# A mixture-of-experts layer in one TensorE array: from 192 slots a pair of experts to 160, with the experts put in order on the chip

## The chip, the cores and the metric

The kernel runs on one core of a Trainium2 chip. The metric is the device time of one execution in microseconds. Everything is float32.

## The reference, cut to what matters

The program is two blocks of a model of width 1024 on 256 tokens: recurrent mixers, attention, a dense feed-forward, and two mixture-of-experts layers. The change touches the first of these, `moe_swiglu`, with 8 experts of hidden size 3584, of which each token takes two:

```
logits = h @ router_w + router_b
top_v, top_i = lax.top_k(logits, 2)
probs = softmax(top_v)
combine = sum(one_hot(top_i, 8) * probs)
for e in range(8):
    out += combine[:, e] * ((silu(h @ w1[e]) * (h @ w3[e])) @ w2[e])
```

256 tokens times 2 choices are 512 rows of work, spread unevenly over the 8 experts. The weights of the layer are 8 x 3 x 1024 x 3584 numbers, 352 MB, each used once.

## The kernel before, in words

All weights stand in DRAM in one stream of chunks of 128 x 2048 numbers (1 MB) in the order of use. The SyncE queue (`ask`, L461) brings them into a ring of 6 chunks; in the expert layers a second ring, `more`, gives 6 further places, in a piece of the arena that the mixers use at other times. Each request waits until TensorE has counted the chunk that stood in the place as used (`used`). For the first expert layer the first 12 chunks are asked for ahead: six by the ring's own loop, six by `load_more` from ScalarE's queue in `context_in`, long before the router has run.

The layer works on pairs of experts (0 and 1, 2 and 3, ...): 4 pairs of 7 blocks, a block being 512 of the 3584 hidden columns and 12 chunks. `gather` multiplies the tokens by a 0/1 selection so that each expert's rows lie together as columns of `xs`; a place for a row is called a slot. An expert has 64 slots of its own, and the pair shares 64 more, which go to the larger of the two, so a pair has 192. If some expert has more rows than slots, a flag is set and `overflow` computes the whole remainder densely; otherwise it is passed over.

The slots are the stationary operand, the weights the moving one. A stationary operand of 64 columns fills half of the 128 x 128 array, so two matmuls with different experts can lie in it side by side, one at columns 0 to 63 and one at 64 to 127. In `pe_block` a step k of an up projection has two such matmuls of 512 moving columns, the shared slots (with the weights of whichever expert is larger, picked by a register, `larger_of`) and the 64 slots of expert a; then the 64 slots of expert b with the 512 weight columns cut in two halves of 256, one half of the array each. There are 16 such steps in a block (two projections, eight k). The down projection has 4 steps (r, k) of two times the pair at 512 columns and one time two halves of 512.

Between them: ScalarE takes SiLU of the first up projection, VectorE multiplies it by the second (L2452 for the first 128 lines of slots, L2455 for the split ones), TensorE turns the product (L2405, L2411), ScalarE copies it out (L2443, L2446), and the down projection uses it. The order within TensorE's queue is the order of the code. TensorE signals `up_at` after the last 512-column matmul of the m = 1 projection, and then still has that half's split matmuls (four steps, 256 columns deep) to do before the turns.

At the end of a pair the next pair's tokens are gathered, and `scatter` adds the pair's outputs back by multiplying with the turned weighted selection (`turn_selection`, L2314).

Of the kernel before, what the change touches and what calls it, by code (L numbers as in the profile page):

```python
# [21 lines left out]
S = 256  # L22
# [16 lines left out]
RING = 6  # L39
# [20 lines left out]
for _name, _t in VEC_TILES:  # L60
# [12 lines left out]
                ("tri", 128), ("slots", 128)]  # L73
# [18 lines left out]
def constants():  # L92
# [31 lines left out]
    out["slots"] = np.broadcast_to(np.arange(128), (128, 128))  # L124
# [214 lines left out]
def build(nc, vec_in, const_in, late_in, stream_in, x_in, ctx_in, pos_in, fin_out, debug=None):  # L339
# [3 lines left out]
    with ctx:  # L343
# [20 lines left out]
        larger = sb("larger", [1, E1 // 2], I32)  # L364
        tiny = sb("tiny", [128, 64])
# [14 lines left out]
        again_in = [signal(f"chunks_in_again{n}") for n in range(2)]  # L380
        gain_at = signal("final_gain_in")
# [69 lines left out]

        @block.sync
        def _(sp):
# [1727 lines left out]

        def moe_shared(E, F, stream_at, combine, gate, aside):
# [19 lines left out]
            pos, tot = carve(B0 + 200, [2, E]), carve(B0 + 216, [2, E])  # L2202
            over_, mxc = carve(B0 + 240, [2, E]), carve(B0 + 280, [1])
            pick, cap, spill = carve(9760, [E]), carve(9770, [E]), carve(9780, [E])
            own, ownw = carve(9790, [2, E]), carve(9810, [2, E])

            picked = pick.rearrange("p (e j) -> p e j", j=2)
# [12 lines left out]

            def weights_of():

                for j in range(2):
                    cp(field(4 + j, P), of_pair(comb[:, :, 0:E], j)).then_inc(*dve_done.next())
                link(tt(ownw, comb[:, :, 0:E], over(pick, 2), ALU.mult))
                link(tt(field(3, P), of_pair(ownw, 0), of_pair(ownw, 1), ALU.add))

            def spilled():

                link(ts(cap, pick, float(SLOTS), float(SLOTS), ALU.mult, ALU.add))  # L2230
                link(tt(over_, pos, over(cap, 2), ALU.is_gt))
                link(tt(comb[:, :, 0:E], comb[:, :, 0:E], over_, ALU.mult))
                link(tt(spill, spill, cap, ALU.subtract))
                link(red(mxc, spill, AX.X, ALU.max))
                link(ts(mxc, mxc, 0.0, None, ALU.is_gt))
                link(cp(larger[0:1, :], picked[0:1, :, 1]))
# [10 lines left out]
            slots = C("slots")[:, 0:SLOTS]  # L2247

            def select(v, p, first):
# [16 lines left out]
            def select_weights(v, p, first):  # L2266
# [8 lines left out]
                for t in range(2):  # L2275
                    for u in range(3):
                        for d in range(1 + u // 2):
                            w_at = 64 * u + 64 * d
                            last = ts(selw[:, t, w_at:w_at + 64], slots,
                                      cur[:, 2 * u + t:2 * u + t + 1],  # L2280
                                      cur[:, 6 + 2 * u + t:7 + 2 * u + t], ALU.is_equal, ALU.mult)
                last.then_inc(selw_at.handle, 1)

            def gather(pe, p, first):
# [15 lines left out]
            def gathered_out(a, p):  # L2300
                for n in range(4):
                    a.wait_ge(gathered.handle, p * 4 + (at["gathered"] + n + 1))
                    act(xs[:, 2 * n:2 * n + 2, :],
                        bank[n][:, 0:384].rearrange("p (k s) -> p k s", k=2), ACT.Copy)\
# [17 lines left out]
            def scatter(pe, p):  # L2322
# [1385 lines left out]
```

## Time and profile before

| | |
|---|---|
| median of 3 runs | 2591.14 us (2589.96 to 2599.2) |
| profiled execution | 2587.38 us, its span 2585.6 us |
| TensorE matmul busy | 2419.4 us, 94% |
| VectorE, ScalarE busy | 21%, 17% |
| DMA over the whole span | 659.79 MB, 255 GB/s |
| mean granted TensorE clock | 0.971 |

The times of a row are from the start of the span. PE is TensorE's matmuls and PEld its weight loads, which run under them. A float32 matmul leaves two records on each, one for each of its two passes. A form such as 128*64 128x512 says: 128 rows and 64 columns of the array, 512 moving columns. A merged row of a timeline counts records and is named by the first form in it.

### The profile page before, as it was taken

What the parts mean: (1) busy time and instruction counts of PE and PEld (TensorE: products, weight loads), DVE (VectorE), ACT (ScalarE), POOL (GpSimd) and SP (SyncE); (2) the same over time, 40 slices, a digit from 0 to 9 for tenths busy, and PEclk for the clock granted to TensorE, in tenths of its full rate; (3) what the DMA queues carried; (4) which work ended last, traced back from release to release, by engine and by line L of the source; (5) the groups of instructions that cost most, each with busy time, mean ns of one, the idle gap of its engine ahead of it and who ended that gap; (6) DMA issues with size and microseconds to landing.
All of it is one profiled execution on the core that took longest, in us unless ns stands there. A gap on an engine that the chain in (4) does not pass through costs nothing.

```text
span 2585.6 us, 37599 instructions
## 1 busy us (share of the span) xinstructions
PE 2419.4 (94%) x15604; PEld 1518.9 (59%) x15605; DVE 552.1 (21%) x1176; ACT 429.9 (17%) x821; POOL 35.1 (1%) x28
## 2 busy tenths in 40 slices
PE   7998899999999888999999999999998897777998
PEld 5787778888787765444444444455445556564544
DVE  2234221001234333000100010010003314812222
ACT  2223211001133213001110110010002134221101
POOL 0001100000001100000000000000000000000000
PEclk9999999999999989999999999999999998889999
DMA  8335453443334564999899989989992112646996
GB/s 338 130 136 207 163 198 123 154 147 131 130 129 178 199 263 194 385 394 393 327 382 393 370 350 384 393 329 387 393 392 89 49 49 100 243 171 283 422 422 287
DMA packets 92010, 659.79 MB, mean 255 GB/s; under 512 B 10112, under 2 KB 11520, under 8 KB 12288
## 3 DMA queue, kind: packets, MB, share of 16 engines
q1 hardware_dynamic: 87840, 636.52, 63.1%
q10 hardware_dynamic: 4064, 21.67, 2.1%
q8 instruction: 88, 1.44, 0.2%
q14 instruction: 18, 0.15, 0.0%
HBM read 657.11 MB, written 1.05 MB: 255 GB/s over the span
## 4 chain that ended last, share of the span: by engine, by line
PE 89%; DVE 6%; ACT 3%; issue 2%; DMA 0%; DVEq 0%; ACTq 0%
PE bank L439 87%; PE bank L2405 1%; DVE arena L3525 1%; PE bank L2411 0%; DVE arena L720 0%; DMA hT<-pos_dram 0%; DVE arena L3469 0%; DVE xT L835 0%; PE bank L1139 0%; ACT L815 0%; ACT arena L812 0%; PE bank L1698 0%; ACT arena L815 0%; DVE arena L3496 0%; DVE arena L3364 0%
## 5 line engine op out<-in xcount | busy, mean ns | idle before, releaser
L439 PE MATMUL bank<-arena 64*64 64x64 f32 (+7 forms) x7472 | 846.8, 359 | 42.1 <-DVE arena L3525 12.9
L439 PEld LDWEIGHTS bank<-arena 64*64 64x64 f32 (+3 forms) x7472 | 479.3, 148 | 409.9 <-issue 328.8
L439 PE MATMUL bank<-hT,ring 128*128 128x256 f32 (+1 forms) x2432 | 591.7, 404 | 19.6 <-ACT hT L745 10.7
L439 PEld LDWEIGHTS bank<-hT,ring 128*128 128x128 f32 x2432 | 470.0, 194 | 129.2 <-issue 66.6
L439 PE MATMUL bank<-ring,arena 128*64 128x256 f32 (+3 forms) x3088 | 531.9, 501 | 5.9 <-DVE weight L2896 3.3
L439 PEld LDWEIGHTS bank<-ring,arena 128*64 128x64 f32 (+1 forms) x3088 | 231.4, 138 | 307.7 <-issue 266.4
L439 PE MATMUL bank<-arena,ring 128*128 128x256 f32 (+3 forms) x944 | 206.3, 380 | 1.6 <-issue 1.6
L439 PEld LDWEIGHTS bank<-arena,ring 128*128 128x128 f32 (+3 forms) x944 | 171.5, 184 | 34.0 <-issue 4.6
L2452 DVE TENSOR_TENSOR arena<-arena,bank 128x512 f32<-128x512 f32 x28 | 19.2, 687 | 758.6 <-PE bank L439 758.6
L439 PE MATMUL bank<-arena,const 128*128 128x256 f32 (+4 forms) x240 | 69.5, 442 | 34.4 <-ACT arena L698 10.8
L439 PE MATMUL bank<-ring,hT 128*32 128x512 f32 x576 | 78.3, 648 | 21.1 <-ACT hT L638 13.0
L2438 ACT ACT_TABLE_LOAD x21 | 26.9, 1283 | 337.2 <-PE bank L439 337.2
L439 PEld LDWEIGHTS bank<-arena,const 128*128 128x128 f32 (+1 forms) x240 | 47.8, 209 | 55.8 <-ACT arena L698 14.8
L2443 ACT ACTIVATE arena<-bank 128x256 f32<-128x256 f32 x56 | 18.4, 381 | 278.4 <-PE bank L2405 278.4
L1915 DVE TENSOR_TENSOR arena<-arena,bank 128x512 f32<-128x512 f32 x11 | 7.6, 687 | 208.3 <-PE bank L439 208.3
L947 ACT ACTIVATE arena<-bank 128x512 f32<-128x512 f32 x36 | 21.5, 597 | 182.6 <-PE bank L439 182.6
L439 PEld LDWEIGHTS bank<-ring,hT 128*32 128x32 f32 x576 | 16.1, 113 | 50.2 <-issue 39.3
L835 DVE SCALAR_TENSOR_TENSOR xT<-bank,mods,xT 128x256 f32<-128x256 f32 x56 | 23.4, 477 | 86.0 <-PE bank L439 86.0
L698 ACT ACTIVATE arena<-xT 128x256 f32<-128x256 f32 x48 | 16.8, 406 | 144.4 <-DVE tiny L718 80.6
L1906 ACT ACTIVATE arena<-bank 128x512 f32<-128x512 f32 x11 | 6.6, 598 | 200.4 <-PE bank L439 200.4
L835 DVE SCALAR_TENSOR_TENSOR xT<-bank,mod,xT 128x256 f32<-128x256 f32 x72 | 31.1, 479 | 29.8 <-PE bank L439 29.8
L2438 ACT ACTIVATE arena<-bank 128x512 f32<-128x512 f32 x28 | 16.7, 597 | 112.8 <-PE bank L439 112.6
(369 smaller groups left out, 1106.2 us busy)
## 6 DMA issues: line engine op xcount, KB each, us to landing
ring<-stream_dram SPq DMA_DIRECT2D x402, 1024.0 KB, 7.1
arena<-stream_dram SPq DMA_DIRECT2D x204, 1024.0 KB, 8.6
arena<-stream_dram ACTq DMA_DIRECT2D x12, 1024.0 KB, 13.7
arena<-late_dram ACTq DMA_DIRECT2D x1, 2432.0 KB, 8.3
const<-const_dram ACTq DMA_DIRECT2D x1, 1664.0 KB, 11.9
xT<-x_dram ACTq DMA_DIRECT2D x1, 1024.0 KB, 14.9
hT<-ctx_dram ACTq DMA_DIRECT2D x1, 1024.0 KB, 5.7
late<-late_dram ACTq DMA_DIRECT2D x1, 1024.0 KB, 7.6
```

Of the source, the lines that this page charges most:

```text
L439: return nc.tensor.matmul(out, lhsT, rhs, start=start, stop=stop)
L698: act(sq[:, k, :], src[:, k, :], ACT.Square).then_inc(*act_done.next())
L835: ins = stt(xT[:, 2 * n + f, :], b[:, f * S:f * S + S], gate[:, 2 * n + f:2 * n + f + 1], xT[:, 2 * n + f, :], ALU.mult, ALU.add)
L947: act(dst, b2[b], ACT.Sigmoid if m >= 14 else ACT.Copy).then_inc(*fed.next())
L1906: act(G1[:, g % 2, :], bank[2 * (g % 2)][:, :], ACT.Silu).then_inc(*silu_at.next())
L1915: tt(gT[:, g % 2, :], G1[:, g % 2, :], bank[2 * (g % 2) + 1][:, :], ALU.mult)\
L2405: last = turn(bank[(4, 0)[j // 2]][:, 128 * (j % 2):128 * (j % 2) + 128], hid[:, 128 * j:128 * j + 128], ident)
L2438: act(G, bank[0][:, :], ACT.Silu).then_inc(silu_at.handle, 1)
L2443: act(flat(hidT)[:, 256 * r:256 * r + 256], bank[(4, 0)[r]][:, 0:256], ACT.Copy)\
L2452: tt(hid[:, 0:512], G, bank[1][:, :], ALU.mult).then_inc(gated.handle, 1)
L3525: tt(to, halves(x, m)[part], to, ALU.mult).then_inc(*dve_done.next())
```

## The change

The two experts of a pair are no longer neighbours by number. After the router, VectorE counts the rows of each expert, ranks the experts, and pairs the one with most rows with the one with fewest, the second with the second last, and so on. The order goes to memory as the chunk number at which each expert's weights begin; SyncE loads these numbers into registers and asks for the chunks by them. The early requests for the layer's first 12 chunks are gone: SyncE waits for the order first (`order_at`), and `context_in` asks for none.

A pair now has 160 slots. The larger expert, now always a, has 64 slots at array columns 64 to 127 as before, in one tile, and 32 in a split group: four tiles of 32 columns, the same 32 slots in each, with a quarter of the weight columns each (128 for up, 256 for down). The smaller expert, b, has 32 slots at columns 32 to 63. The 32 slots at columns 0 to 31 are a's if it has at least 64 rows more than b, otherwise b's. So the places are 96 and 64, or 128 and 32.

A step of an up projection is now: b's tile of 32 and the chosen one's tile of 32, 512 columns each; a's tile of 64, 512 columns; the four quarter tiles, 128 columns each. They are issued in this order, and the quarters follow within each step k and not after four steps. In the down projection they follow after both k. `scatter` adds the split part with four row tiles of 32.

```diff
+        def first_chunk(eng, place):
+
+            return eng.value_load(order[0:1, place:place + 1], min_val=0, max_val=MOE1_CH - 12 * BLOCKS_1 // (E1 // 2) + 1)
+
...
-            with sp.Fori(1, FIRST_AT // RING + 1) as again:
+            with sp.Fori(1, FIRST_AT // RING) as again:
                 for n in range(RING):
                     ask(n, (again - 1) * RING + n + 1, again * RING + n)
 
-            with sp.Fori(1, BLOCKS_1) as i:
-                for n in range(2 * RING):
-                    ask(n, (i - 1) * 12 + (FIRST_AT + n + 1), i * 12 + (FIRST_AT + n))
+            sp.wait_ge(order_at.handle, 1)
+            blocks = BLOCKS_1 // (E1 // 2)
+            for p in range(E1 // 2):
+                first = [first_chunk(sp, 2 * p + j) for j in range(2)]
+                if p == 0:
+
+                    for n in range(2 * RING):
+                        ask(n, FIRST_AT - (RING - n - 1 if n < RING else 0),
+                            first[n % 2] + (FIRST_AT + n // 2 * 2))
+                with sp.Fori(1 if p == 0 else 0, blocks) as b:
+                    for n in range(2 * RING):
+                        ask(n, b * 12 + ((p * blocks - 1) * 12 + FIRST_AT + n + 1),
+                            first[n % 2] + b * 12 + (FIRST_AT + n // 2 * 2))
...
-                a.wait_ge(*dve_done.all())
-                a.wait_ge(*evac.all())
-                for n in range(RING):
-                    load_more(a, FIRST_AT, n, more_in[n])
...
+                return tt(product[:, 0:n, :, :], ap.unsqueeze(2).to_broadcast([128, n, E, E]),
+                          moved.unsqueeze(1).to_broadcast([128, n, E, E]), ALU.mult)
 
             def slots_of():
 
-                position(E, pos, tot, spill)
-                both = spill.rearrange("p (e j) -> p e j", j=2)
-                tt(picked[:, :, 0], both[:, :, 0], both[:, :, 1], ALU.is_ge).then_inc(*dve_done.next())
-                link(tt(picked[:, :, 1], both[:, :, 0], both[:, :, 1], ALU.is_lt))
-                link(tt(own, pos, over(pick, 2), ALU.mult))
-                for j in range(2):
-                    ts(field(1 + j, P), of_pair(pos, j), -1.0, None, ALU.add).then_inc(*dve_done.next())
-                link(tt(field(0, P), of_pair(own, 0), of_pair(own, 1), ALU.add))
-                link(ts(field(0, P), field(0, P), -1.0 - SLOTS, None, ALU.add))
+                cp(vals[:, 3, :], C("firsts")).then_inc(*dve_done.next())
+                position(E, pos, tot, count)
+                link(stt(key, count, 16.0, C("iota")[:, 0:E], ALU.mult, ALU.subtract))
+                link(tt(beats, over(key, E), along(key, E), ALU.is_gt))
+                link(red(rank, beats, AX.X, ALU.add))
+                link(tt(moved, over(rank, E), along(C("places"), E), ALU.is_equal))
+                link(in_order(vals, 4))
+                link(red(sorted_, product, AX.X, ALU.add))
+                cp(order[0:1, :], sorted_[0:1, 3, :]).then_inc(*order_at.next())
+                by_two = sorted_[:, 2, :].rearrange("p (e j) -> p e j", j=2)
+                tt(less, by_two[:, :, 0], by_two[:, :, 1], ALU.subtract).then_inc(*dve_done.next())
+                pos_a, pos_b = [of_pair(sorted_[:, 0:2, :], j) for j in range(2)]
+                ts(field(1, P), pos_b, -1.0, None, ALU.add).then_inc(*dve_done.next())
+                ts(field(2, P), pos_a, -1.0, None, ALU.add).then_inc(*dve_done.next())
+                link(tt(diff, pos_a, pos_b, ALU.subtract))
+                link(ts(extra, less, 64.0, None, ALU.is_ge))
+                link(stt(diff, diff, 64.0, over(extra, 2), ALU.subtract, ALU.mult))
+                link(stt(field(0, P), pos_b, 33.0, diff, ALU.subtract, ALU.add))
 
...
 
-                for j in range(2):
-                    cp(field(4 + j, P), of_pair(comb[:, :, 0:E], j)).then_inc(*dve_done.next())
-                link(tt(ownw, comb[:, :, 0:E], over(pick, 2), ALU.mult))
-                link(tt(field(3, P), of_pair(ownw, 0), of_pair(ownw, 1), ALU.add))
+                link(in_order(comb[:, :, 0:E], 2))
+                link(red(weights, product[:, 0:2, :, :], AX.X, ALU.add))
+                w_a, w_b = [of_pair(weights, j) for j in range(2)]
+                cp(field(4, P), w_b).then_inc(*dve_done.next())
+                cp(field(5, P), w_a).then_inc(*dve_done.next())
+                link(tt(diff, w_a, w_b, ALU.subtract))
+                link(tt(diff, diff, over(extra, 2), ALU.mult))
+                link(tt(field(3, P), diff, w_b, ALU.add))
...
-                link(ts(cap, pick, float(SLOTS), float(SLOTS), ALU.mult, ALU.add))
+                by_two = cap_of.rearrange("p (e j) -> p e j", j=2)
+                ts(by_two[:, :, 0], extra, 32.0, 96.0, ALU.mult, ALU.add).then_inc(*dve_done.next())
+                ts(less, extra, -1.0, 1.0, ALU.mult, ALU.add).then_inc(*dve_done.next())
+                link(ts(by_two[:, :, 1], extra, -32.0, 64.0, ALU.mult, ALU.add))
+                link(tt(beats, moved.rearrange("p j e -> p e j"), over(cap_of, E), ALU.mult))
+                link(red(cap, beats, AX.X, ALU.add))
                 link(tt(over_, pos, over(cap, 2), ALU.is_gt))
                 link(tt(comb[:, :, 0:E], comb[:, :, 0:E], over_, ALU.mult))
...
                 v.wait_ge(cur_at.handle, p + (at["cur"] + (1 if first else 2)))
                 for t in range(2):
-                    for u in range(3):
-                        last = ts(sel[:, t, 64 * u:64 * u + 64], slots, cur[:, 2 * u + t:2 * u + t + 1],
+                    for u, (n, w) in enumerate(((0, 32), (32, 32), (64, 96))):
+                        last = ts(sel_[:, t, n:n + w], slots[:, 0:w], cur[:, 2 * u + t:2 * u + t + 1],
                                   None, ALU.is_equal)
...
                 for k in range(KD):
                     for t in range(2):
-                        last = mm(bank[k // 2][:, k % 2 * 192:k % 2 * 192 + 192],
-                                  htok[:, t, k * 128:k * 128 + 128], sel[:, t, :],
+                        last = mm(bank[k // 2][:, k % 2 * 160:k % 2 * 160 + 160],
+                                  htok[:, t, k * 128:k * 128 + 128], sel_[:, t, :],
...
-                for d in range(4):
-                    for h, half in enumerate(HALVES):
-                        last = mm(out[2 * h + d // 2][:, d % 2, :], ysplit[half, d * 128:d * 128 + 128],
-                                  selwT[half, S:2 * S], start=False, stop=d % 2 == 1)
-                    if d % 2:
-                        last.then_inc(scattered.handle, 1)
+                for d in range(2):
+                    for q in (0, 2, 1, 3):
+                        last = mm(out[q][:, d, :], ysplit[QUARTERS[q], d * 128:d * 128 + 128],
+                                  selwT[QUARTERS[q], S:2 * S], start=False, stop=d == 1)
...
+
+                        def shared_up(k):
+                            for q in range(4):
+                                last = mm(bank[2 + m][QUARTERS[q], 0:128], xs_[:, 4 * h + k, 128:160],
+                                          a[:, k, 128 * q:128 * q + 128], start=h == k == 0,
+                                          stop=h == 1 and k == 3)
+                            if k == 3:
+                                last.then_inc(used.handle, 2)
+                        apart = first and m == h == 0
                         for k in range(4):
                             start, end = h == k == 0, h == 1 and k == 3
                             if first and m == 0 and k % 2 == 0:
                                 pe.wait_ge(xg_at.handle, p * 4 + (at["xg"] + 2 * h + k // 2 + 1))
-                            mm(bank[m][64:128, :], xs[:, 4 * h + k, 64:128], a[:, k, :], start, end)
-                            last = mm(bank[m][0:64, :], xs[:, 4 * h + k, 0:64], larger_of(n, 512 * k),
-                                      start, end)
-                        if h == 1:
-                            last.then_inc(up_at.handle, 1)
-                        if first and m == h == 0:
+                            mm(bank[m][QUARTERS[1], :], xs_[:, 4 * h + k, 32:64], b[:, k, :], start, end)
+                            mm(bank[m][QUARTERS[0], :], xs_[:, 4 * h + k, 0:32], larger_of(n, 512 * k),
+                               start, end)
+                            last = mm(bank[m][64:128, :], xs_[:, 4 * h + k, 64:128], a[:, k, :], start, end)
+                            if end:
+                                last.then_inc(up_at.handle, 1)
+                            if not apart:
+                                shared_up(k)
+                        if apart:
 
                             pe.wait_ge(xg_at.handle, p * 4 + (at["xg"] + 3))
-                        for k in range(4):
-                            for j, half in enumerate(HALVES):
-                                last = mm(bank[2 + m][half, 0:256], xs[:, 4 * h + k, 128:192],
-                                          b[:, k, 256 * j:256 * j + 256], start=h == k == 0,
-                                          stop=h == 1 and k == 3)
-                                if k == 3:
-                                    last.then_inc(used.handle, 1)
+                            for k in range(4):
+                                shared_up(k)
...
-                for c in range(2):
-                    last = turn(bank[2][:, 128 * c:128 * c + 128], hid[:, 512 + 128 * c:640 + 128 * c], ident)
-                last.then_inc(hid_turned.handle, 1)
+                turn(bank[2][:, 0:128], hid[:, 512:640], ident).then_inc(hid_turned.handle, 1)
...
                         for d in range(2):
                             cols = slice(512 * d, 512 * d + 512)
-                            mm(bank[5 + d][64:128, :], hidT[:, 2 * r + k, 64:128], a[:, k, cols],
+                            mm(bank[5 + d][QUARTERS[1], :], hidT[:, 2 * r + k, 32:64], b[:, k, cols],
                                start, end)
-                            mm(bank[5 + d][0:64, :], hidT[:, 2 * r + k, 0:64],
+                            mm(bank[5 + d][QUARTERS[0], :], hidT[:, 2 * r + k, 0:32],
                                larger_of(n, 1024 * k + 512 * d), start, end)
+                            mm(bank[5 + d][64:128, :], hidT[:, 2 * r + k, 64:128], a[:, k, cols], start, end)
                     if r == 0:
                         pe.wait_ge(hidT_at.handle, i * 3 + (at["hT"] + 3))
                     for k in range(2):
                         start, end = first and r == k == 0, stop and r == k == 1
-                        for d, half in enumerate(HALVES):
-                            last = mm(bank[7][half, :], splitT[:, k, 64 * r:64 * r + 64],
-                                      b[:, k, 512 * d:512 * d + 512], start, end)
-                            if k == 1:
-                                last.then_inc(used.handle, 1)
+                        for q in range(4):
+                            last = mm(bank[7][QUARTERS[q], 0:256],
+                                      splitT_[:, 64 * r + 32 * k:64 * r + 32 * k + 32],
+                                      a[:, k, 256 * q:256 * q + 256], start, end)
+                        if k == 1:
+                            last.then_inc(used.handle, 2)
```

The selections, copies and products shrink with the slots (`Gsplit` from 256 to 128 columns, one turn at L2411 where there were two). `overflow` reads the order as well. A new constant of 96 slot numbers and two of 8 take the place of one of 128.

## Rows read from the trace of the kernel before

**Rows 1.** The page, busy time: engine, us (share of the span), instructions.
```profile
PE 2419.4 (94%) x15604; PEld 1518.9 (59%) x15605; DVE 552.1 (21%) x1176; ACT 429.9 (17%) x821; POOL 35.1 (1%) x28
```

**Rows 2.** Table of stretches: us, busy of PE, PEld, DVE, ACT, POOL, clock, DMA share, GB/s.
```profile
1032.00:1227.00 195.00, 195.00 (x1114) 80.55 (x1110) 7.33 (x13) 18.99 (x36) 0.00 (x0) 1.00 0.99 391
2400.00:2550.00 150.00, 150.00 (x784) 72.46 (x782) 39.43 (x112) 13.10 (x30) 0.00 (x0) 1.00 1.01 422
```

**Rows 3.** Timeline around the start of the first expert layer: start, us, engine, line, form.
```profile
998.69 0.17 DVE L2155 TENSOR_TENSOR arena<-arena 128x16 f32<-128x16 f32 x1
...
999.94 0.17 DVE L2254 COPY arena<-arena 128x12 f32<-128x12 f32 x1
...
1001.37 6.87 PE L439 MATMUL bank<-arena 128*128 128x192 f32 x32 [3.27 <-DVE arena L2262]
...
1011.56 1.24 PE L439 MATMUL bank<-ring,arena 128*64 128x512 f32 x2 [3.32 <-DVE weight L2896]
```

**Rows 4.** Timeline at the end of that layer, VectorE.
```profile
1947.61 1.29 DVE L2343 COPY arena<-bank 128x512 f32<-128x512 f32 x2 [11.04 <-PE bank L439]
```

**Rows 5.** Waits, 1040 to 1940 us: who for whom, total us, times, longest.
```profile
DVE arena L2452 <- PE bank L439: 751.7, 27, 30.1
```

**Rows 6.** Waits of the DMA queue, 1040 to 1900 us.
```profile
SPq L461 <- PE bank L439: 677.1, 155, 14.6
```

**Rows 7.** The chain in order of time, first expert layer: start, us, what.
```profile
1259.87 0.59 PE bank L2314 x4
...
1270.93 0.59 PE bank L2405 x4
1271.52 0.41 PE bank L2411 x2
1271.92 31.10 PE bank L439 x176
1303.02 0.59 PE bank L2405 x4
...
1496.13 0.59 PE bank L2314 x4
```

**Rows 8.** Timeline of weight loads behind the turns of one block.
```profile
1131.85 0.20 PEld L439 LDWEIGHTS bank<-arena 128*64 128x64 f32 x4 [0.17 <-ACT arena L2443]
1132.33 0.14 PEld L439 LDWEIGHTS bank<-arena 128*64 128x64 f32 x2 [0.29 <-issue]
1132.76 0.14 PEld L439 LDWEIGHTS bank<-arena 128*64 128x64 f32 x2 [0.29 <-issue]
```

**Rows 9.** Timeline of weight loads of modulation matmuls, four tiles of 32 columns.
```profile
826.20 0.16 PEld L439 LDWEIGHTS bank<-ring,hT 128*32 128x32 f32 x8 [0.17 <-issue]
826.66 0.13 PEld L439 LDWEIGHTS bank<-ring,hT 128*32 128x32 f32 x4 [0.30 <-issue]
```

**Rows 10.** Timeline of matmuls, from 128*128 to 96*128.
```profile
118.11 0.59 PE L439 MATMUL bank<-hT,ring 128*128 128x256 f32 x2
118.54 0.82 PE L439 MATMUL bank<-arena 96*128 96x128 f32 x4
```

**Rows 11.** Timeline of matmuls around the turns of one block.
```profile
1129.46 1.47 PE L439 MATMUL bank<-arena 128*64 128x256 f32 x12
1130.86 0.66 PE L2405 MATMUL bank<-const,arena 128*128 128x128 f32 x4
1131.48 0.44 PE L2411 MATMUL bank<-const,arena 128*128 128x128 f32 x2
1131.85 1.51 PE L439 MATMUL bank<-arena 128*64 128x512 f32 x6
```

**Rows 12.** Timeline of matmuls, from 128*128 to tiles of 32 columns.
```profile
825.24 1.04 PE L1139 MATMUL bank<-const,arena 128*128 128x128 f32 x8
826.20 2.78 PE L439 MATMUL bank<-ring,hT 128*32 128x512 f32 x24
```

More of the change, by code:

```diff
@@ L72 @@
 CONST_TILES += [("start", CHUNK), ("causal", 384), ("halfident", 64), ("iota", 16), ("group", 16),
-                ("tri", 128), ("slots", 128)]
+                ("tri", 128), ("slots", 96), ("places", 8), ("firsts", 8)]
 CONST_AT, _n = {}, 0
@@ L123, in constants @@
     out["tri"] = p <= q
-    out["slots"] = np.broadcast_to(np.arange(128), (128, 128))
+    places = [0, 7, 1, 6, 2, 5, 3, 4]
+    out["places"] = np.broadcast_to(np.array(places), (128, E1))
+    firsts = np.arange(E1) // 2 * (MOE1_CH // (E1 // 2)) + np.arange(E1) % 2
+    out["firsts"] = np.broadcast_to(firsts, (128, E1))
+    out["slots"] = np.broadcast_to(np.arange(96), (128, 96))
     out["eps"] = np.broadcast_to(np.array([EPS, 1e-12, 64e-5]), (128, 3))
@@ L364, in build @@
         larger = sb("larger", [1, E1 // 2], I32)
+        order = sb("order", [1, E1], I32)
         tiny = sb("tiny", [128, 64])
@@ L2180, in of_pair @@
             return ap.rearrange("p t (e j) -> p t e j", j=2)[:, :, :, j]
+        sel_, xs_ = carve(8192, [2, 160]), carve(22300, [KD, 160])
+        splitT_ = flat(gT)[:, 512:640]
+        QUARTERS = [slice(32 * q, 32 * q + 32) for q in range(4)]
         def moe_shared(E, F, stream_at, combine, gate, aside):
@@ new lines, in moe_shared @@
+            product, moved = carve(9500, [4, E, E]), carve(9760, [E, E])
+            beats = product[:, 0, :, :]
+            vals, sorted_ = carve(9824, [4, E]), carve(9856, [4, E])
+            pos, count = vals[:, 0:2, :], vals[:, 2, :]
+            key, rank = carve(9888, [E]), carve(9896, [E])
+            extra, less = carve(9904, [P]), carve(9908, [P])
+            diff, weights = carve(9912, [2, P]), carve(9920, [2, E])
+            cap_of, cap, spill = carve(9936, [E]), carve(9944, [E]), carve(9952, [E])
@@ L2231, in spilled @@
                 link(tt(over_, pos, over(cap, 2), ALU.is_gt))
                 link(tt(comb[:, :, 0:E], comb[:, :, 0:E], over_, ALU.mult))
-                link(tt(spill, spill, cap, ALU.subtract))
+                link(tt(spill, count, cap, ALU.subtract))
                 link(red(mxc, spill, AX.X, ALU.max))
                 link(ts(mxc, mxc, 0.0, None, ALU.is_gt))
-                link(cp(larger[0:1, :], picked[0:1, :, 1]))
+                link(cp(larger[0:1, :], less[0:1, :]))
                 link(cp(flag[0:1, 0:1], mxc[0:1, :]))
@@ L2275, in select_weights @@
                 for t in range(2):
[L2276 to L2281, printed above, removed]
+                    four = [128, 4, 32]
+                    for u, dst, src in (
+                            (0, selw[:, t, 0:32], slots[:, 0:32]), (1, selw[:, t, 32:64], slots[:, 0:32]),
+                            (2, selw[:, t, 64:128], slots[:, 0:64]),
+                            (2, selw[:, t, 128:256].rearrange("p (q s) -> p q s", q=4),
+                             slots[:, 64:96].unsqueeze(1).to_broadcast(four))):
+                        last = ts(dst, src, cur[:, 2 * u + t:2 * u + t + 1],
+                                  cur[:, 6 + 2 * u + t:7 + 2 * u + t], ALU.is_equal, ALU.mult)
                 last.then_inc(selw_at.handle, 1)
@@ L2332, in scatter @@
                 pe.wait_ge(y_at.handle, p * 3 + (at["y"] + 3))
[L2333 to L2338 removed]
+                for d in range(2):
+                    for q in (0, 2, 1, 3):
+                        last = mm(out[q][:, d, :], ysplit[QUARTERS[q], d * 128:d * 128 + 128],
+                                  selwT[QUARTERS[q], S:2 * S], start=False, stop=d == 1)
+                        if d == 1 and q >= 2:
+                            last.then_inc(scattered.handle, 1)
             def y_out(v, p):
@@ L2798, in load_more, with overflow @@
             return a.dma_start(more[:, n, :], stream_in[at + RING + n]).then_inc(landed.handle, 16)
-        def overflow(R, J, P, stream_at, flag_at, gate, times, again_in):
+        def overflow(R, J, P, stream_at, flag_at, gate, times, again_in, ordered=False):
             fring = more
@@ L2827, in _ @@
                 any_over = a.value_load(flag[0:1, 0:1])
+                if ordered:
+                    a.wait_ge(order_at.handle, 1)
+                    first = [first_chunk(a, j) for j in range(2)]
                 with a.If(any_over != 0):
@@ L2844, in _ @@
                     for n in range(RING):
-                        load_more(a, stream_at, n, again_in)
+                        if ordered:
+                            at = first[n % 2] + (stream_at + RING + n // 2 * 2)
+                            src = stream_in[bass.ds(at, 1), :, :].rearrange("a p n -> (a p) n")
+                            a.dma_start(more[:, n, :], src).then_inc(again_in.handle, 16)
+                        else:
+                            load_more(a, stream_at, n, again_in)
                     a.wait_ge(f_weight.handle, R * J + 2)
```

24 lines of the change are left out of this document (11 added, 13 removed).

## The prediction

> **What bounds the kernel now.** I read the profile of before from the outside in. The page and the table of stretches come first [rows 1, 2]: TensorE is busy 94% of the span, and in the first expert layer (1011.56 to 1947.61 us) [rows 3, 4] it is busy all the time at a granted clock of 1.00, the higher of the two levels, 2.4 GHz. DMA moves 391 GB/s there with a share of 0.99, which looks like a second bound, but the second expert layer draws 422 GB/s from the same kind of ring. So I asked who waits. Of the layer's waits none is TensorE's for a transfer: the longest is VectorE's for TensorE [rows 5], and the DMA queue itself waited 677.1 us for TensorE to give buffers back [rows 6]. The stage is bound by TensorE; the 391 GB/s are the rate at which it eats.
>
> The chain gives the period [rows 7]. From the turns at L2405 in one block to those of the next it is 1303.02 - 1270.93 = 32.09 us; from the turns of one pair's selection (L2314) to those of the next 1496.13 - 1259.87 = 236.26 us, so a pair costs 7 x 32.09 = 224.6 plus 11.6 us of gather, scatter and their neighbours. Four pairs make 28 blocks, 898 us of the span. The time of the change is decided by what one block costs.
>
> **What a block is made of.** A float32 matmul runs as two passes, two records. In the weight loads of the steady stretch two 64-column tiles load together every 0.43 us [rows 8], 1132.76 - 1132.33 (0.429 over many steps): 512 moving columns cost 0.858 us for two passes, and the second tile is free beside the first. Four tiles of 32 do it too: in the modulation matmuls four loads start together, 0.46 us after the first group [rows 9]. So cost goes by columns in the deepest tile, 0.858 per 512, if the tiles lie side by side. Before, a step k of an up projection is 512 + 256 columns, 1.287 us, sixteen to a block = 20.6; a step of the down projection is 2 x 512 + 512, 2.57, four to a block = 10.3. Together 30.9; the other 1.2 us of the 32.09 are the turns and the edges around them.
>
> After, the up step is written as 512 + 128 columns (1.07 us) and the down step as 2 x 512 + 256 (2.15), in all 25.7 us: 5.2 less. This holds only if the 64-column tile at columns 64 to 127 runs beside the two 32-column tiles at 0 and 32. The trace has no such neighbours, so I looked at what it costs to change the shape of tile at all.
>
> **A change of tile shape.** In a steady flow a record reaches 0.16 us into its successor: the 256-column rows of 128*128 at 118.11 + 0.59 = 118.70 reach past 118.54, where 96*128 begins [rows 10]. No gap there: a shape of 96 costs nothing. But from 128*64 to 128*128 it is 1129.46 + 1.47 = 1130.93 against 1130.86, 0.07 [rows 11], and from 128*128 to 128*32 it is 825.24 + 1.04 = 826.28 against 826.20, 0.08 [rows 12]. The way back to 128*64 repeats it (1131.48 + 0.44 against 1131.85, 0.07), and both stand in each of the 28 blocks. So 0.09 us are lost at each such change, though the same instruction after its own shape, on the same columns, loses nothing. Behind it the first weight load is not hidden: the second pass comes 1132.33 - 1131.85 = 0.48 after the first, not 0.43, with a 64-tile [rows 8], and 0.46 with a 32-tile [rows 9]. I take 0.095 + 0.05 = 0.147 into the 64-tile and 0.095 + 0.03 = 0.122 out of it into 32-tiles.
>
> What does this gap say of tiles that don't overlap? It is not a conflict over columns: identical columns follow each other without it, 96 of 128 follow 128 without it, and only the change among 128, 64 and 32 pays. That is how an array behaves that must run empty before its division is altered. If so, it must run empty also when a tile of 64 comes behind tiles of 32, and then nothing of the one lies beside the other. The Trainium skill, "TensorEngine Tiling (Array Packing)", Key Properties, says so: changing the tiling mode, not just the tile, drains TensorE. The trace agrees in that 0.09 us are lost at every change; whether disjoint tiles pay too no row shows. By that rule this change comes out at the long time below, without it at the short one.
>
> **The sum, with draining.** Up step: tiles at 32 and 0 together 0.858, into the 64-tile 0.147, its own 0.858, out 0.122, the four quarters of 128 columns 0.218 (512 x 0.25 of 0.858, rounded up for four loads that take 0.13 us together [rows 9]): 2.203 us. Sixteen: 35.2. Down: for each k, r and d 0.858 + 0.147 + 0.858 + 0.122 = 1.985, eight: 15.9; quarters of 256 columns 0.43, four: 1.7. Together 52.8 us against 30.9: +21.9. Four tiles that start 0.007 us after one another (0.13 against 0.11) add at each change about 0.02, 24 times: +0.5.
>
> **The tail of the block.** The product at L2452 starts when the last up tile of the pair of banks is whole, takes 0.69, and the turns wait for it. Before, 4 x 0.43 = 1.7 us of the smaller expert's matmuls stand between and hide it. Now only the last quarter group (0.22) does: TensorE would be free about 0.4 us after the 64-tile, VectorE is done about 1.0 after: +0.6. One turn less (0.11) is lost in the wait for ScalarE's copy: nothing. Block: 32.1 + 21.9 + 0.5 + 0.6 = 55.1, +23.0, times 28 = +644 us.
>
> **The pair.** Gather: 16 matmuls of 160 columns, not 192 (its 32 records took 6.87 at 192 [rows 3]): -0.9. Scatter: the shared part in four row tiles with 2 rounds of 256 columns, not 4: -0.9. Four pairs: -7 us. VectorE's wider selections are hidden in blocks of 55 us.
>
> **The start.** Ahead of the selection, from the end of L2155 (998.86) to L2254 (999.94), stood 7 small operations, 1.1 us [rows 3]. Now there are 15 or so, two of 256 elements for which I take 0.4 each (nearest: 0.25 for 64 elements), about 3 us: +2. More in the weights and the spill flag: +1.5, but the flag (1006.3) had 2 us in hand before the gathered copies were out. TensorE's first block starts at 1012 to 1014 where it was 1011.56: +1. The transfers lose more: all 12 chunks used to lie ready; now SP asks for them when the order is known, about 1001, behind two register loads of perhaps 1 us each (TensorE sat 3.3 us behind two such loads and a branch [rows 3]). A chunk takes 1.05 MB / 422 GB/s = 2.49 us [rows 2], so the first two are there by about 1010 with 2 us for the way, and the rest arrive every 2.5 us, where a drained block uses one in 4.6. Nothing is paid at that pace. Taken as +1; ends 0 and +10. SP's further value loads, two a pair, stand behind twelve requests already out: hidden.
>
> **Sum.** The profiled execution took 2587.38 (span 2585.6 and 1.8 around it): 2587.4 + 644 - 7 + 1 = 3225. It is 3.8 below the median of the three runs, 2591.14, within the 9 us by which those differ; I leave the sum at 3225.
>
> **Bounds.** Low: changes of shape cost only the loss of overlap, 24 x 0.858 - 5.2 = 15.4 a block, +431: 3010. High: the quarters wait for their loads (0.13 more a group, 20 groups = 2.6 a block, +73) SP's start costs 10, and the edges of a block 1 us more, +28: 3340.
>
> **Rivals.** *(B) Disjoint tiles of unlike size do run side by side.* For it: 64-tiles and 32-tiles each overlap perfectly among themselves [rows 8, 9], and no row shows a gap where tiles don't overlap. Against it: the gap that goes by shape and not by columns. The Trainium skill, "TensorE: Matmul & The Clock Gate", Part 3, describes tiles as masks of 32-column strips, each of which may hold its own weights and run concurrently; by it this would be the case. TensorE's block would be 25.7 + 1.2 + 0.6 = 27.5 us, below the 12 x 2.49 = 29.8 that 12 chunks take at 422 GB/s: DMA becomes the bound, and the 12 chunks that no longer wait ready cost what they were worth. 336 x 2.49 = 835 from about 1003, last chunk's work 4: 1843 against 1947.6 for the stage's last product [rows 4]: 2587 - 105 = 2482. This case ends on the other side; it decides from the point where at least 16.0 of the 20.6 us (24 x 0.858) of 64-tile work in a block lie beside the 32-tiles, since 32.1 - 27.5 = 4.6 can be lost before a block is as long as now.
>
> *(C) Draining, but partly hidden*, as when the quarters alone start beside the 64-tile or the 64-tile's loads run ahead: 2700 to 3000.
>
> *(D) An expert has more rows than its place and the whole layer is computed again.* The reference's inputs give the eight experts 9, 96, 59, 75, 47, 103, 61 and 62 rows: pairs 103 + 9 (places 128 + 32), 96 + 47, 75 + 59, 62 + 61 (96 + 64). All fit, one exactly; should one row go over, 56 rounds of 6 chunks (15 us) and some 41 us of dense matmuls (24576 columns by 0.858 per 512), unhidden, add 3 ms: about 6300.
>
> **Chances.** Draining 0.80; B 0.13; C 0.05; D 0.02. The range for 8 in 10 is that of the first case with its bounds, 3010 to 3340, which leaves out the rest. Faster by over 0.5% (what a measurement of this kernel can just tell, 13 us): B, 0.13. Within 0.5%: 0.02, where B and a costly drain cancel. Slower: 0.85.
>
> **What would show it.** In the table of stretches DMA falls to about 230 GB/s in the layer and the waits of the queue for TensorE grow; the period from L2405's turns to the next is near 55 us. In the loads of one k step, the 64-tile's load starts 0.95 us after the two 32-tiles' and not 0.01 after; a group of four quarters follows 1.0 later. The product at L2452 is waited for by TensorE, 0.6 us a block. Were the period near 30 us, loads of 64 and 32 starting together, and waits for ring or arena on TensorE, B holds and I was wrong in reading the gap as emptying of the whole array. If only the first chunks are late, the start was mis-sized.

## The result, and the profile after

The changed kernel takes 3229.78 us (median of 4 runs, 3222.07 to 3236.38); the kernel before took 2591.05 us beside it. The ratio is 1.2456, with a 95% interval from 1.2417 to 1.2494. The forecast was 3225 us, in a range of 3010 to 3340. The profiled execution took 3227.32 us, 639.9 more than that of before.

The stretch of the expert layer, as in [rows 2] (columns as there):

```profile
1100.00:1400.00 300.00, 296.00 (x1687) 73.11 (x1688) 6.93 (x15) 15.77 (x35) 0.00 (x0) 1.00 0.60 230
```

TensorE is busy for 296 of 300 us, at the same granted clock of 1.00 (2.4 GHz) as before, and DMA moves 230 GB/s where it moved 391. The same 12 chunks a block are merely asked for more slowly. In the queue's own waits (1040 to 2500 us) the time behind TensorE is 87% of the window; before it was 677.1 of 860 us, 79% [rows 6]:

```profile
SPq L471 <- PE bank L445: 1266.0, 156, 23.6
```

Waits in the layer, 1040 to 2500 us (who for whom: total us, times, longest), against [rows 5], which cover 900 us:

```profile
DVE arena L2507 <- PE bank L445: 1259.6, 26, 53.8
PEld bank L445 <- issue: 1048.3, 1275, 4.7
...
PE bank L2460 <- DVE arena L2507: 13.6, 26, 0.5
...
PE bank L445 <- issue: 8.5, 2, 4.3
```

L2507 is the product that stood at L2452, L2460 the turns that stood at L2405. Two rows are new: TensorE waits for the product, 26 times 0.52 us, and twice it stands idle for 4.3 us released by nothing on record.

The chain over a block, against [rows 7] (start, us, what):

```profile
1106.26 0.45 PE bank L2460 x2
...
1106.73 0.39 ACT arena L2498
...
1107.16 52.73 PE bank L445 x296
...
1160.01 0.70 DVE arena L2507
...
1160.76 0.45 PE bank L2460 x2
```

From turns to turns it is 1160.76 - 1106.26 = 54.50 us, not 32.09. And inside an up step the weight loads show where it goes, against [rows 8, 9] (start, us, engine, form, records):

```profile
1099.90 0.19 PEld L445 LDWEIGHTS bank<-arena 128*64 128x64 f32 x2 [0.84 <-issue]
1100.90 0.36 PEld L445 LDWEIGHTS bank<-arena 128*32 128x32 f32 x12 [0.81 <-issue]
1102.10 0.19 PEld L445 LDWEIGHTS bank<-arena 128*64 128x64 f32 x2 [0.84 <-issue]
```

The two records of the 64-tile load at 1099.90 with nothing beside them. Then nothing is loaded for 0.81 us, and 1.00 after the 64-tile the 32-tiles begin (12 records: both passes of four quarters and of the two wide tiles), and 1.20 after these the next 64-tile. A step is 1102.10 - 1099.90 = 2.20 us. Before, two tiles loaded together every 0.43.

### The profile page after: what moved, and what is told of

It is laid out like the page before. It is cut to its first block, busy times and chain, and to the rows that moved or that the text cites. A ratio compares the mean times of both kernels' runs of the same rounds, so it can differ in the third digit from the quotient of the medians.

```text
span 3225.5 us, 44762 instructions
## 1 busy us (share of the span) xinstructions
PE 3031.8 (94%) x19160; PEld 1501.7 (47%) x19161; DVE 548.2 (17%) x1191; ACT 420.4 (13%) x821; POOL 35.1 (1%) x28
## 4 chain that ended last, share of the span: by engine, by line
PE 90%; DVE 6%; ACT 2%; issue 2%; DMA 0%; DVEq 0%; ACTq 0%
PE bank L445 88%; DVE arena L2507 1%; DVE arena L3588 0%; PE bank L2460 0%; ACT arena L2498 0%; DVE arena L740 0%; DMA hT<-pos_dram 0%; DVE arena L3532 0%; DVE xT L855 0%; PE bank L1159 0%; ACT L835 0%; ACT arena L832 0%; PE bank L1718 0%; ACT arena L835 0%; DVE arena L3427 0%
## 5 line engine op out<-in xcount | busy, mean ns | idle before, releaser
L445 PE MATMUL bank<-arena 64*64 64x64 f32 (+9 forms) x9040 | 1152.2, 364 | 46.9 <-DVE arena L3588 13.0
L445 PE MATMUL bank<-ring,arena 128*32 128x128 f32 (+4 forms) x5104 | 842.9, 435 | 14.3 <-issue 11.0
L445 PEld LDWEIGHTS bank<-arena 64*64 64x64 f32 (+4 forms) x9040 | 478.5, 138 | 733.5 <-issue 647.4
L445 PEld LDWEIGHTS bank<-ring,arena 128*32 128x32 f32 (+2 forms) x5104 | 218.3, 114 | 636.6 <-issue 634.9
L2507 DVE TENSOR_TENSOR arena<-arena,bank 128x512 f32<-128x512 f32 x28 | 19.3, 688 | 1366.9 <-PE bank L445 1366.9
L855 DVE SCALAR_TENSOR_TENSOR xT<-bank,mod,xT 128x256 f32<-128x256 f32 x72 | 31.1, 479 | 29.8 <-PE bank L445 29.8
```

Of the source, the lines that this page charges most:

```text
L445: return nc.tensor.matmul(out, lhsT, rhs, start=start, stop=stop)
L855: ins = stt(xT[:, 2 * n + f, :], b[:, f * S:f * S + S], gate[:, 2 * n + f:2 * n + f + 1], xT[:, 2 * n + f, :], ALU.mult, ALU.add)
L2507: tt(hid[:, 0:512], G, bank[1][:, :], ALU.mult).then_inc(gated.handle, 1)
```

## The experiments

**All tiles of 32.**

```diff
-  last = mm(bank[m][64:128, :], xs_[:, 4 * h + k, 64:128], a[:, k, :], start, end)
+  for q in (2, 3):
+      last = mm(bank[m][QUARTERS[q], :], xs_[:, 4 * h + k, 32 * q:32 * q + 32], a[:, k, :], start, end)
```

and the same in the down projection.

> The changed kernel with the larger expert's 64-column tile cut into two tiles of 32 (columns 64 to 95 and 96 to 127), in the up and the down projection; the same 160 slots, order and arithmetic. Every matmul of a block but the turns is now of one shape, and a step has 8 tiles where it had 7. Emptying theory (a change between tiles of 32 and of 64 empties the array): nothing is lost, an up step falls from 2.20 us to 0.858 + 0.218 = 1.08, TensorE's block to about 27.5 us, DMA at 422 GB/s becomes the bound with 29.8 us a block: about 2480 to 2500 us, faster than before. Small-tile theory (the cost is in the number of loads and matmuls a step, whatever their shapes): 8 instead of 7 tiles, a step of 2.2 us or more: 3230 to 3350 us.

2502.99 us, ratio to before 0.9666 (0.9643 to 0.9688). One more matmul a step, and 727 us less than the changed kernel. The gaps of 0.81 to 0.84 us are gone, and four tiles load together every 0.43 us:

```profile
1099.90 0.78 PEld L445 LDWEIGHTS bank<-arena 128*32 128x32 f32 x16
1100.98 0.13 PEld L445 LDWEIGHTS bank<-arena 128*32 128x32 f32 x4 [0.30 <-issue]
1101.41 0.13 PEld L445 LDWEIGHTS bank<-arena 128*32 128x32 f32 x4 [0.30 <-issue]
```

Its chain over some blocks:

```profile
1085.16 4.57 PE bank L445 x64
...
1090.48 24.42 DMA ring<-stream_dram
1115.03 4.57 PE bank L445 x64
...
1264.17 0.45 PE bank L2462 x2
...
1291.87 0.45 PE bank L2462 x2
```

In the first pair it leads through DMA: 1115.03 - 1085.16 = 29.87 us a block, the rate of 422 GB/s. In the second pair it leads through TensorE alone, 1291.87 - 1264.17 = 27.70 us: chunks have piled up during gather and scatter, and during 6.5 us in which TensorE stands idle before the pair's first block (see "The pairs written out"). The same slots and the same arithmetic, in tiles of one shape, need about half the time a block.

**The same matmuls, grouped by shape**, so that the 64-tile is visited 6 times a block instead of 24 (the down projection is grouped by r in the same way):

```diff
   for k in range(4):
       start, end = h == k == 0, h == 1 and k == 3
...
       mm(bank[m][QUARTERS[0], :], xs_[:, 4 * h + k, 0:32], larger_of(n, 512 * k), start, end)
+  for k in range(4):
+      start, end = h == k == 0, h == 1 and k == 3
       last = mm(bank[m][64:128, :], xs_[:, 4 * h + k, 64:128], a[:, k, :], start, end)
...
-      if not apart:
-          shared_up(k)
...
+  for k in range(4):
+      shared_up(k)
```

> The changed kernel with the same matmuls grouped by shape: in each half projection first the 32-column tiles at 0 and 32 of all four steps, then the four 64-tiles, then the quarters of all four steps; in the down projection by r likewise. Trips to the 64-tile fall from 24 to 6 a block, and nothing can lie side by side. Emptying theory: the overlap was lost already, so only 18 trips of 0.27 to 0.29 us are saved (5.0), and the quarters behind hide the product (0.6): period 54.5 to 48.9 us, about 3070 us. If tiles of unlike shape did lie side by side in part, taking them apart would cost: 3230 us or more. Small-tile theory: the same number of instructions, no change, 3220 to 3235.

3078.91 us, ratio 1.1873 (1.185 to 1.1897), 3070 expected. Chain:

```profile
1104.50 0.38 PE bank L2460 x2
...
1105.34 48.24 PE bank L445 x304
1153.58 0.38 PE bank L2460 x2
```

The period is 49.08 us. Taking the tiles apart wholly did not cost, it saved 5.42 us a block. With 0.59 us of it for the covered product (two experiments on), 18 trips (each a change to the 64-tile and back) give (5.42 - 0.59) / 18 = 0.27 us a trip. Nor had the tiles lain side by side in part with dearer trips to make up for it: all tiles one shape after the other are 16 x (2 x 0.858 + 0.218) + 8 x 2 x 0.858 + 4 x 0.43 = 46.4 us, with 6 trips of 0.27 and the 1.2 us of turns and edges 49.2, and 49.08 were measured.

**The kernel before, one operand narrowed.**

```diff
-  last = mm(bank[m][0:64, :], xs[:, 4 * h + k, 0:64], larger_of(n, 512 * k), start, end)
+  last = mm(bank[m][0:32, :], xs[:, 4 * h + k, 0:32], larger_of(n, 512 * k), start, end)
```

and the same in the down projection. Everything else is the kernel before.

> The kernel before with one number changed: the stationary operand at array columns 0 to 63 is narrowed to its first 32 columns in both projections (32 shared slots of each pair are left out of the computation). Number, order, length and operands of the matmuls are as before, the tile of 64 beside it too. Emptying theory: every step's 64-tile and 32-tile now follow one another, 24 x (0.858 + 0.27) = 27 us a block more, period 32.1 to 59 us, about 3350 us. Small-tile theory: the same count and fewer columns to load, 2590 us. Disjoint tiles run side by side: 2590.

3347.01 us, ratio 1.2917 (1.2891 to 1.2943): 754 us for less work by the same instructions. Its loads, and its chain from turns to turns:

```profile
1100.35 0.14 PEld L439 LDWEIGHTS bank<-ring,arena 128*32 128x32 f32 x2 [0.81 <-issue]
1101.33 0.19 PEld L439 LDWEIGHTS bank<-ring,arena 128*64 128x64 f32 x2 [0.84 <-issue]
1102.33 0.14 PEld L439 LDWEIGHTS bank<-ring,arena 128*32 128x32 f32 x2 [0.81 <-issue]
```

```profile
1116.88 0.59 PE bank L2405 x4
...
1175.87 0.59 PE bank L2405 x4
```

Narrow and wide tile load 0.98 and 1.00 us after each other, where two of 64 loaded together [rows 8]. The period is 58.99, so 26.90 more, over 24 visits 1.121 us: the tile's own 0.858 and 0.263 for the two changes of shape. Here neither the number of tiles and loads nor their order has changed, only the likeness of the two.

**The last quarters behind the steps.**

```diff
-  apart = first and m == h == 0
+  apart = first and m == h == 0
+  behind = apart or m == h == 1
...
-  if not apart:
+  if not behind:
       shared_up(k)
```

with the four `shared_up(k)` after the loop where `behind` holds.

> The changed kernel with the quarter matmuls of the last half projection (m = 1, h = 1) issued after its four steps and not within them, as the kernel before has its shared part. Four groups of quarters (0.9 us) then stand between the last 64-tile and the turns and cover the product of VectorE. If the wait of the turns for the product is worth the 0.6 us a block that I summed: 28 x 0.6 = 17 us less, 3213. If TensorE's order there is indifferent: 3230.

3209.98 us (3208.28 to 3211.75), 19.8 below the changed kernel. Chain:

```profile
1109.94 0.38 PE bank L2462 x2
...
1163.85 0.38 PE bank L2462 x2
```

Period 53.91, 0.59 us less than 54.50: the turns' wait for the product, as summed. 28 blocks of it are 16.5 of the 19.8 us.

**The pairs written out.** TensorE's `with pe.Fori(0, P - 1) as p` in the layer becomes `for p in range(P - 1)`.

> The changed kernel with TensorE's loop over the pairs of the first expert layer written out (no branch back to the pair's start; the loop over the inner blocks stays). In the changed kernel TensorE stands idle twice, 4.3 us each, between the scatter of a pair and the first block of the next, released by nothing on record; the kernel before has no such gap. If the gap is the branch back to code that has to be fetched again: both gaps go, 8.5 us less, 3221 us. If it is a register load or a wait for VectorE or DMA: no change, 3230.

3215.73 us (3210.28 to 3221.58), 14 below the changed kernel where 8.5 was expected. The selection's turns (L2362, L2314 before) mark the pairs. In the changed kernel:

```profile
1032.79 0.59 PE bank L2362 x4
...
1431.05 0.59 PE bank L2362 x4
...
1829.78 0.59 PE bank L2362 x4
...
2221.47 0.59 PE bank L2362 x4
```

That is 398.3, 398.7 and 391.7 us. With the pairs written out:

```profile
1028.78 0.59 PE bank L2362 x4
...
1420.50 0.59 PE bank L2362 x4
...
1812.23 0.59 PE bank L2362 x4
...
2203.96 0.58 PE bank L2362 x4
```

Three times 391.7. The branch back to the start of a pair had cost 6.6 and 7.0 us, 13.6 in all, more than the idle gap of 4.3. The stretch from a pair's first block to the turns, in the changed kernel, behind the first branch, behind the second, and in the last pair, which has no branch before it:

```profile
1410.85 20.20 PE L445 MATMUL bank<-ring,arena 128*32 128x512 f32 x112 [4.30 <-issue]
...
1809.04 20.74 PE L445 MATMUL bank<-ring,arena 128*32 128x512 f32 x112 [4.23 <-issue]
...
2203.51 17.95 PE L445 MATMUL bank<-ring,arena 128*32 128x512 f32 x112
```

The same 112 records take 2.25 and 2.79 us longer behind the gap. The granted clock (columns as in [rows 2]) tells why:

```profile
1410.00:1415.00 5.00, 4.15 (x8) 0.79 (x10) 0.96 (x6) 0.00 (x0) 0.00 (x0) 0.50 0.01 3
1415.00:1420.00 5.00, 5.00 (x16) 0.67 (x12) 0.00 (x0) 0.00 (x0) 0.00 (x0) 0.93 0.00 0
```

TensorE had run at 1.00 up to the gap; by the end of the gap it stood at 0.50, the lower level of 1.2 GHz, and it was back at 1.00 at 1416 us, after some 5 us of matmuls. Gap and slow stretch together are 4.30 + 2.25 = 6.55 and 4.23 + 2.79 = 7.02 us, which is the whole price of the two branches. With the pairs written out there is neither: the 112 records at 1402.67 take 17.83 us, at 1.00. What the gap itself is, the runs don't show beyond that it hangs on the branch. Code that has to be brought in again would fit, and so would the instruction queue's count (88 packets before, 114 in the changed kernel, 110 here). The kernel before had the same branch and three even pairs of 236.3 us, one of them in [rows 7], with fewer matmuls a block (176 records, 296 in the changed kernel's chain).

**Both repairs, in the kernel of 32-tiles.**

> All tiles of 32, with the last quarters behind and TensorE's pairs written out: the two repairs that shorten TensorE's work in the layer, in the kernel that no longer empties the array. If DMA bounds the layer, nothing comes of them: 2503 us, within 5. If TensorE does: 0.6 us times 28 and twice 6.5 us, 30 us less: 2473.

2500.95 us, ratio 0.9648 (0.9632 to 0.9665), 2.0 us below the first experiment and not to be told from it. TensorE now waits for chunks in many places:

```profile
PE bank L445 <- DMA ring<-stream_dram: 23.4, 52, 1.7
...
PE bank L445 <- DMA arena<-stream_dram: 8.7, 19, 0.6
```

Within the layer the repairs did win something. From VectorE's L2171, just ahead of the ordering of the experts, to the copy of the layer's last product (L2391) it is 853.1 us, and 858.9 in the first experiment. There the rings fill while TensorE stands idle behind the branch, and DMA falls to 337 GB/s from 1240 to 1260 us; here it moves 420. Most of these 5.8 us are lost again behind the layer, before and in the first block of the second expert layer. The chain there, in the first experiment and here:

```profile
2261.72 1.26 issue
2262.99 7.11 PE bank L445 x32
...
2253.89 4.28 issue
2258.17 10.10 PE bank L445 x32
```

TensorE stands idle for 4.28 us instead of 1.26, and the 32 records behind it take 10.10 instead of 7.11: the granted clock is 0.50 from 2258 to 2264 us, and 1.00 in the first experiment's. Why the gap is longer here no run shows. So of some 30 us of TensorE's time about 6 reached the layer's time, and 2 the kernel's.

**The order written in as constants**, so that the first 12 chunks come early again:

```diff
-  first = [first_chunk(sp, 2 * p + j) for j in range(2)]
+  first = KNOWN[2 * p:2 * p + 2]
```

> The kernel with all tiles of 32 (first experiment), with the order of the experts written into it as constants, as it comes out for these inputs, so that the first 12 chunks are asked for ahead again, the ring's by SyncE and the others from ScalarE's queue, as in the kernel before. The order is still computed on the chip, but no transfer waits for it. If DMA at 422 GB/s bounds the all-32 kernel from the order to the end of the layer, the late start is on its path: 12 chunks of 2.49 us ready ahead, less the 8 to 10 us before TensorE's first block in which they would have come anyway: 20 to 25 us less, about 2480 us. If TensorE bounds it (27.7 us a block), about 0 to 5 us less, 2500 us.

2489.94 us, ratio 0.96 (0.958 to 0.9619): 13 us less than the first experiment, not 20 to 25. I took it that TensorE had become the bound and hid the rest, and added the two repairs.

> All tiles of 32, the order written in as constants (first 12 chunks ahead), the last quarters behind and TensorE's pairs written out. With the order known ahead but without the two repairs TensorE waited 4 us for chunks in the whole layer, so TensorE, with its 27.7 us a block and its 13 us of idle time at the pairs, was nearly the bound and hid part of what the early chunks give. If so, the repairs, worth 2 us in the kernel with the late order, are worth more here: DMA then bounds, 20 to 25 us under the same kernel with the late order (2500.95), 2476 to 2481 us. If the late order only ever cost 13 us, they give nothing: 2488.

2488.57 us (2486.77 to 2489.76). That explanation fell: with the repairs the early chunks are worth 12.4 us (2500.95 - 2488.57), not more than without. In the layer alone, measured as above, the four kernels take 858.9 us (first experiment), 853.1 (repairs), 843.2 (constants) and 841.0 (both): the early chunks are worth 15.7 us without the repairs and 12.0 with them, and the repairs are worth 2.1 us with early chunks, less than the 5.8 without. What I had missed is in the transfer rate from 1000 to 1100 us of this kernel, 40 slices of 2.5 us:

```profile
GB/s 20 311 92 7 0 0 7 0 3 144 370 305 413 423 429 423 426 416 413 419 429 416 419 419 426 416 429 419 410 419 423 419 426 423 419 419 419 423 423 426
```

The rings are full after 1006, and DMA then rests until about 1023, when TensorE gives back the first chunk. TensorE's first block starts at 1015.9, and four steps (over 5 us) must pass before a chunk is free. The kernel that waits for the order starts its transfers at 1005.5. So of the 29.8 us that 12 chunks are worth, 17.5 are the time in which nothing could be moved ahead.

## Why the prediction was right, and where it was off

*The bound.* TensorE bounded the layer and still does; no wait for a transfer appeared, DMA at 230 GB/s was foretold.

*A change of shape empties the array, also between disjoint tiles.* This was the step that decided, and it rested on reading a gap between tiles that did overlap. One of these readings carries less than I gave it: the way back to 128*64 at 1131.85 stands behind a wait for ScalarE [rows 8]. The runs show that a 64-tile and 32-tiles on disjoint columns don't overlap at all. The narrowed operand shows it by itself; the all-32 kernel shows that the loss goes with the unlike shape, and the grouped one that no overlap was left to lose. The Trainium skill, "TensorEngine Tiling (Array Packing)", Key Properties, states that a change of tiling mode drains TensorE. The runs agree: the tiles follow one another, and a trip there and back costs 0.263 to 0.27 us (3 runs) above the tile's own time. How much of that is the emptying and how much the weight load behind it, they don't separate. Case B was wrong: that tiles use different columns does not make them run side by side.

*The price.* An up step was summed to 2.203 us and takes 2.20. A trip was summed to 0.269 and costs 0.27 and 0.263. The block was put at +23.0 and is +22.4: 28 times 22.41 = 627 us, not 644. The 0.5 us a block for tiles that start one after another does not show: a step takes what was summed without it, so the gaps probably held it already.

*The tail.* 0.6 us, measured 0.59.

*The pairs.* The last one, without the branch, is 391.69 - 7 x 54.50 = 10.2 us beside 11.6: -1.4 each, -1.8 summed. The branch back to the pair, 13.6 us of idle time and half clock, is a term that the sum lacked. It nearly made up for the 17 us too many in the blocks, so the total of 3225 is closer than its terms, by luck.

*The start.* Summed +1 with ends 0 and 10, measured 1014.84 - 1011.56 = 3.3 us. The rows against [rows 3]:

```profile
999.93 0.17 DVE L2171 TENSOR_TENSOR arena<-arena 128x16 f32<-128x16 f32 x1
...
1002.02 0.16 DVE L2247 CAST order<-arena 1x8 int32<-1x8 f32 x1
...
1003.12 0.17 DVE L2300 COPY arena<-arena 128x12 f32<-128x12 f32 x1
...
1003.73 3.13 SPq L471 DMA_DIRECT2D ring<-stream_dram  x6
...
1004.51 7.06 PE L445 MATMUL bank<-arena 128*128 128x160 f32 x32 [5.25 <-DVE arena L2308]
...
1014.84 0.27 PEld L445 LDWEIGHTS bank<-ring,arena 128*32 128x32 f32 x4 [3.52 <-issue]
```

1.2 us of it lie ahead of the change (L2171, which was L2155, starts at 999.93 and not 998.69). The new operations took 3.0 us from its end to L2300 (1.1 before), as summed. The first block follows the end of the gather by 3.3 us in both kernels. What the sum had wrong is the gather, which was to be 0.9 us shorter and took 7.06 us where it had taken 6.87: it ran at a granted clock of 0.50 until 1009 us, before only until 1004. The order is out at 1002.2, SyncE's first request at 1003.73, 1.5 us later, the two register loads among what lies between. TensorE waited for none of these chunks.

*Case B's own sum* can be read from the kernel of 32-tiles: TensorE's block 27.70 (27.5 summed), DMA 29.87 (29.8), total 2503 where I had 2482. The stage ends at 1861.7, not 1843. Of these 19 us 3.6 are the start (SyncE's first request at 1006.6, 1003 assumed) and 5.8 what the two repairs win in the layer, mostly transfers that rest behind the branch with full rings. How the other 9 divide between the rate and the last block's tail, taken as 4 us, is not separated.

**Account of the 639.9 us:** blocks +627.5, pairs -5.8, branch +13.6, start +3.3; sum 638.6, and 1.3 are left, 1.1 of them behind the layer (639.1 us from the copy of its last product to the end of the span, 638.0 before).

## What to carry to other kernels

In these runs tiles of the TensorE array ran side by side only where all were of one shape; a tile of 64 columns beside tiles of 32 waited its turn, and they for it. Only these two widths, with 128 rows and float32, were tried. Where widths differ, try the wide one cut to the narrow shape: here one more matmul a step turned +25% into -3.3%.

When a stage has two bounds that lie close together (here 32.1 us a block for TensorE and 29.8 for DMA), work out the second before the first is repaired: 5.2 us a block were cut from TensorE's columns, but only 2.2 reached a block's time, 62 of the 88 us won by the kernel of 32-tiles. The rest is gather and scatter, under which the transfers now run on, less the late start.

After an idle gap on TensorE, read the granted clock of the matmuls behind it: here it cost 2.3 and 2.8 us on top of gaps of 4.3 and 4.2.

## What else the runs showed of the hardware

A tile may be narrower than 128 without paying for a change of shape: 96 rows follow 128 with no gap [rows 10], and 128 columns follow 96 with none either (the records of 128*96 at 80.84 us reach 81.87, the 128*128 begin at 81.70). A visit to the 64-tile from 32-tiles and back costs 0.263 to 0.27 us over its own 0.858.

A branch back to a long loop body cost TensorE 6.6 and 7.0 us in the changed kernel: 4.3 and 4.2 us of idle time released by nothing on record, then some 5 us of matmuls at a granted clock of 0.50. In the kernel of 32-tiles the idle time is 6.5 us. The kernel before and the one with the narrowed operand, which has as many instructions, have the branch and no gap.
